# Norm factors laid over all partitions: float32 matmuls with the identity, or transposes

**Profile.** One profiled execution on the slowest core, in us unless ns is written; L12 is line 12 of the kernel. 1 busy time (PEld: TensorE's weight loads), 2 busy tenths in 40 slices (PEclk: granted clock), 3 DMA queues, 4 the chain that ended last, 5 costly groups with the idle time before them and its releaser, 6 DMA issues.

```text
span 879.0 us, 12114 instructions; the slowest of 8 cores (874.8 to 879.0 us)
## 1 busy us (share of the span) xinstructions
PE 849.3 (97%) x4676; PEld 722.6 (82%) x4676; DVE 546.3 (62%) x1009; ACT 347.5 (40%) x600; POOL 16.1 (2%) x17
## 2 busy tenths in 40 slices
PE   5999999989999999999999999999999989999998
PEld 3877787768888888888888888887767889999998
DVE  5478878888877777532577776533456855633521
ACT  5337676764444444311344443322223463311210
POOL 0000000000000000000000000000130000000000
PEclk9989999999999999999999999999999988999999
DMA  9422111123223333332223333422049738998961
GB/s 260 123 79 75 56 49 48 48 64 105 96 80 100 98 102 113 115 113 72 72 96 95 97 114 132 138 72 75 22 124 325 218 100 235 285 336 252 313 216 62
DMA packets 31688, 113.75 MB, mean 129 GB/s; under 512 B 5136, under 2 KB 5648, under 8 KB 31376
## 3 DMA queue, kind: packets, MB, share of 16 engines
q1 hardware_dynamic: 31632, 112.98, 41.3%
HBM read 111.22 MB, written 0.44 MB: 127 GB/s over the span
## 4 chain that ended last, share of the span: by engine, by line
PE 82%; DVE 10%; ACT 4%; issue 2%; DMA 1%; SPq 0%; ACTq 0%; DVEq 0%
PE psA L523 10%; PE psB L523 10%; PE psB L513 9%; PE psB L514 9%; PE psB L515 9%; PE psA L513 9%; PE psA L514 9%; PE psA L515 9%; DVE pt_lo L1551 1%; DVE neg_top L1535 1%; ACT w_hi L859 1%; DVE w_lo L1223 1%; ACT probs L1003 1%; PE psD L821 1%; PE psC L821 1%
## 5 line engine op out<-in xcount | busy, mean ns | idle before, releaser
L859 ACT CAST w_hi<-raw 128x1024 fp32r<-128x1024 f32 (+1 forms) x94 | 103.2, 1098 | 116.0 <-PE psA L515 65.9
L1223 DVE TENSOR_TENSOR w_lo<-raw,w_hi 128x1024 fp32r<-128x1024 f32 (+1 forms) x94 | 122.1, 1299 | 13.2 <-ACT w_hi L859 12.9
L513 PE MATMUL psA<-in_hi,w_hi 128*128 128x512 f32 x280 | 113.3, 405 | 10.5 <-DVE w_lo L1223 10.5
L513 PE MATMUL psB<-in_hi,w_hi 128*128 128x512 f32 x280 | 114.3, 408 | 0.4 <-issue 0.4
L515 PE MATMUL psB<-in_hi,w_lo 128*128 128x512 f32 x280 | 110.2, 394 | 0.0
L514 PE MATMUL psB<-in_lo,w_hi 128*128 128x512 f32 x280 | 110.1, 393 | 0.0
L514 PE MATMUL psA<-in_lo,w_hi 128*128 128x512 f32 x280 | 109.8, 392 | 0.0
L515 PE MATMUL psA<-in_hi,w_lo 128*128 128x512 f32 x280 | 109.7, 392 | 0.0
L1113 ACT ACTIVATE mix<-mix,vc 128x512 f32<-128x512 f32 (+1 forms) x88 | 48.8, 555 | 137.5 <-DVE mix L1266 80.6
L513 PEld LDWEIGHTS psA<-in_hi,w_hi 128*128 128x128 f32 x280 | 53.0, 189 | 21.3 <-DVE w_lo L1223 10.5
L513 PEld LDWEIGHTS psB<-in_hi,w_hi 128*128 128x128 f32 x280 | 53.2, 190 | 11.8 <-issue 1.0
(11 more groups left out here) (233 smaller groups left out, 1417.0 us busy)
## 6 DMA issues: line engine op xcount, KB each, us to landing
raw<-in_w_up SPq DMA_DIRECT2D x88, 512.0 KB, 4.1
raw<-in_w_down SPq DMA_DIRECT2D x32, 704.0 KB, 6.3
raw<-in_w_in SPq DMA_DIRECT2D x36, 512.0 KB, 6.7
raw<-in_w_out SPq DMA_DIRECT2D x16, 512.0 KB, 4.4
raw<-in_w_gate SPq DMA_DIRECT2D x16, 512.0 KB, 7.1
h<-in_x SPq DMA_DIRECT2D x4, 512.0 KB, 8.9
mix<-in_w_proj SPq DMA_DIRECT2D x2, 1024.0 KB, 8.1
mix<-mix SPq DMA_DIRECT2D x20, 64.0 KB, 2.0
```

Of the source, the lines that this page charges most:

```text
L513: nc.tensor.matmul(out, hi_w, hi, start=first, stop=False)
L859: nc.scalar.copy(w_hi[g % PARTS][:].rearrange("p k n -> p (k n)")[:, 0:n], raw[ring_of(l, s, k)][:, 0:n]).then_inc(hi_made[s].sem, 1)
L1223: nc.vector.tensor_tensor(w_lo[i][:].rearrange("p k n -> p (k n)")[:, 0:n], raw[ring_of(l, s, k)][:, 0:n], w_hi[i][:].rearrange("p k n -> ...
```

**Starting point.**

- time before, median of 3 runs: 880.14 us (879.7 to 880.99)
- profiled execution, its own time: 880.75 us
- its slowest core's span: 879.0 us (all cores 874.8 to 879.0)
- granted TensorE clock, slowest core / highest: 0.988 / 0.996
- PE busy: 849.3 us (97%)
- VectorE busy: 546.3 us (62%)
- ScalarE busy: 347.5 us (40%)
- chain that ended last: PE 82%, DVE 10%, ACT 4%, issue 2%, DMA 1%

**Reference program.**

```python
def rmsnorm(x, g):
    y = xf * lax.rsqrt(jnp.mean(xf * xf, axis=-1, keepdims=True) + EPS) * g

for i in range(DEPTH):                       # 2 layers
    z = rmsnorm(h, attn_norm_g[i]) @ w_in[i]
    q, k, v, gb, gc, u = jnp.split(z, SPLITS, axis=-1)
    q = apply_axial_rope(rmsnorm(q, q_norm_g[i]), cos, sin)
    k = apply_axial_rope(rmsnorm(k, k_norm_g[i]), cos, sin)
    o_attn = bidir_gqa(q, k, v)
    o_conv = gb * dwconv3(gc * u, mix_conv_w[i])
    mixed = concatenate([rmsnorm(o_attn, attn_out_g[i]), rmsnorm(o_conv, conv_out_g[i])])
    h = h + mixed @ w_out[i]
    f = dwconv3(rmsnorm(h, ffn_norm_g[i]) @ w_up[i], ffn_conv_w[i])
    g, up = jnp.split(f, 2, axis=-1)
    h = h + (jax.nn.silu(g) * up) @ w_down[i]
    h = h + jax.nn.sigmoid(h @ w_ple_gate[i]) * (p[i] @ w_ple_proj[i])
```

**Modification.** The factors that stand as the stationary operand (a column of reciprocals repeated 128 times, or the widened copy) and the identity as the moving operand stay the same, as do the output, the waits and the places. The operation is `nc.tensor.transpose` in place of `nc.tensor.matmul`, in the two functions that lay factors over the partitions. The kernel already has transposes of this form for the attention probabilities (L616) and for v (L589).

```diff
@@ factor_spread
                     by = f_inv[f % 2][0:rows, 2 * t:2 * t + 1].to_broadcast([rows, P])
                     if wide:
                         by = f_wide[f % 2][0:rows, t * P:(t + 1) * P]
-                    mm = nc.tensor.matmul(ps[bank][:, c0:c1], by, ident[0:rows, 0:rows], start=True, stop=True)
+                    mm = nc.tensor.transpose(ps[bank][:, c0:c1], by, ident[0:rows, 0:rows])
                 mm.then_inc(f_spread.sem, 1)
@@ queries_factor
                         by = f_wide[0][0:W_OWN, j * P:(j + 1) * P]
-                        mm = nc.tensor.matmul(ps["D"][:, j * W_OWN:(j + 1) * W_OWN], by, ident[0:W_OWN, 0:W_OWN],
-                                              start=True, stop=True)
+                        mm = nc.tensor.transpose(ps["D"][:, j * W_OWN:(j + 1) * W_OWN], by, ident[0:W_OWN, 0:W_OWN])
                     mm.then_inc(f_spread.sem, 1)
```

**Forecast.** TensorE, busy for 97% of the span, was taken to bound the kernel. Its 5.9 us less work, minus 0.9 and 0.5 us absorbed in waits, gave 4.5 us: 875.7 us, range 873.6 to 878.4 us.

**After the run.** The edit saved 0.5% of the run time.

| | before | after |
|---|---|---|
| time, median | 880.88 us (6 runs) | 876.14 us (6 runs, 875.29 to 876.59) |
| ratio | | 0.995, 95% interval 0.9939 to 0.9961 |
| slowest core's span, profiled execution | 879.0 us | 873.5 us |
| PE busy / records | 849.3 us / 4676 | 843.7 us / 4625 |

The kernel is faster by 4.7 us by the medians, by 4.4 us (3.4 to 5.4) by the ratio. (One run of before took 907.34 us, and one run each of three of the experiments 943.68 to 973.08 us; the ratios leave such slow runs out.)

What follows compares the result with a forecast made beforehand.

Steps and rivals of the forecast that it cites:

- The main cause: At 12 groups of four and 3 single blocks, transposes save TensorE 0.115 us a block, 5.9 us of work in all.
- What is absorbed: Third and fifth head factors of layer 0: 0.9 us becomes waiting; query factors of layer 1: some 0.5 us more swallowed.
- the fourth head factor: Layer 0, not named among the absorbed spreads: its group's 0.46 us counted as carried through to the end.
- the convolution factor of layer 0: Layer 0, not named separately: its group's 0.46 us counted as TensorE's own time, carried through to the end.
- The risk of the clock: One more 33 us stretch at granted clock 0.90 costs 3.3 us; two on the last core give about 882 us.

**Why the prediction was right, and which step of it was off.**

The forecast was 875.7 us, in a range of 873.6 to 878.4 us; the kernel took 876.14 us where it had taken 880.88 us. The direction, the mechanism and the size held. Two of the steps did not, and the clock was priced too high.

**The main cause** is TensorE's own time. A factor laid over the partitions by a float32 matmul with the identity is two records for each block of 128 tokens, by a transpose one; the records fell from 102 to 51. In a stream of work a group of four blocks went from 0.81 to 0.36 us from start to start. Where TensorE is the engine that everything waits for, this came off the end whole: 1.39 us for the first three groups, 0.47 us for the attention norm of layer 0, 0.96 us for the two groups behind it, and 0.46 us each for the input and key norms of layer 1. Put back as idle transposes behind the signal, so that the factors still came early, the work took back 3.3 of the 4.4 us that the change gives on cores of equal clock. 36 further idle transposes at three places in the stream cost 3.6 us, 0.11 us each at two of them.

**What is absorbed, as forecast.** The spreads of the third and fifth head factor of layer 0 and of the query factors of layer 1 were to be worth nothing, since TensorE waits right behind them. It held: the stretch with the third took 9.21 us in both kernels, the one with the fifth 130.22 and 130.32 us (129.3 us in both on cores at full clock throughout), and the kernel with transposes at these three places alone took 880.90 us, ratio 1.0002 (0.9992 to 1.0012). TensorE's wait for the next squares went from 1.7 to 2.2 us, and the wait behind the query factors from 0.7 to 1.2 us: the gain is there, as waiting. More work there is absorbed too, as long as the clock is full: with 12 further idle transposes behind each of these three spreads the kernel took 876.50 us, and on the two cores of its profile that kept full clock behind the sums of the fifth head factor they cost nothing at the third head factor, 0.2 us at the fifth and 0.4 us at the query factors, where they hold TensorE for 1.2 us each. On the six others half clock fell just there, and the stretch of the fifth took 1.7 us more, of which half clock alone makes some 0.5 us; there the work was not absorbed.

**The term that was mis-sized: the fourth head factor.** The sum counted its 0.46 us as carried through. On cores at full clock it isn't: from the fourth to the fifth head sums the shortest core took 8.46 us in both kernels, since TensorE then waits for the squares of the fifth head factor too (0.9 us before on core 2, 1.3 us after on core 4). The chain that the sum was read from is that of the slowest core, and this core ran at half clock just there, so that TensorE arrived late and no wait showed. By full-clock stretches eight groups of 0.46 us (3.7 us) and three single blocks (0.17 us for the last of them) are left, about 4.1 us instead of 4.5. On cores at half clock in this stretch the spread is worth more. On core 7 it took 1.56 us from start to start before,

```profile
56.34 1.91 PE L570 MATMUL psD<-mat,f_wide 128*128 128x128 f32 x8
57.90 0.70 PE L513 MATMUL psB<-in_hi,w_hi 128*128 128x512 f32 x1
```

and 0.70 us after, and the medians over all cores have 0.44 us for the stretch. That the sum came out near after all is in part luck with where the half clock fell.

**The step that held by another way: the convolution factor of layer 0.** The prediction had it as TensorE's time. But the job behind it waits until VectorE has used the factor to empty its bank: from start to start it comes 0.50 us behind the matmul before it, in both kernels, where 0.23 us is usual. By this wait the saving of TensorE's time alone would not have come off here (no run has it without the earlier factor); the gain of 0.46 us was whole because the factor, and with it VectorE's read, came earlier by as much. With the factor early and TensorE's work put back, the job started after 0.23 us, and 0.36 us of the gain between the convolution and the FFN sums stayed. So about 0.4 us of the 4.4 us hangs on latency. Of the rest of the 1.1 us that this kernel kept at equal clock, parts of 0.02 to 0.08 us lie in the other stretches; what lies at the fourth head factor and over layer 1 between the attention and the FFN sums can't be told from the clock, which differs there between cores.

**The risk of the clock** did not come true. The slowest core of an execution had a mean granted clock of 0.9880 after and 0.9891 before, and by the spans at 0.988 and 0.992 (874.3 and 871.7 us after) a difference of 0.001 is worth 0.65 us; so it took some 0.7 us from the gain at most. The price was set too high: one more stretch of 33 us at 0.90 was to cost 3.3 us, but on the core that had just this before, the fourth to the fifth head sums took 10.56 us where 8.46 us is full clock, 2.1 us more, as part of the loss falls into a wait. In the kernel with the work put back the clock of the slowest core was higher, 0.9916, and hid more than a microsecond of the cost. Why its half-clock stretches are shorter is not settled by these runs.

**What to carry to other kernels.**

A float32 matmul with the identity that only moves data costs two records where a transpose costs one; on an engine that is busy 97% of the span this is worth its full time at every place but those where that engine waits next. Read each place for the wait right behind it before summing, and read it on a core whose clock was full there: at half clock the slack disappears from the trace. And compare kernels that differ by half a per cent by cores of the same granted clock, since one core with 0.004 less clock ends 2.6 us later; then look where the half clock fell, stretch by stretch, since the same loss of clock cost 0.07 us ahead of a wait of TensorE and 1.0 us elsewhere.

**What the runs showed of the hardware.**

- In the profiled executions of the kernels before and after, half clock came in three places, for differing lengths and not on every core: between 49 and 65 us, behind a wait of TensorE of 1.7 or 2.2 us or the next one of 0.9 or 1.3 us (the granted clock from 45 to 70 us was 0.86, 0.93 or 1.00); between 84 and 94 us, behind a wait of 1.8 us (0.83 or 1.00); and between 705 and 750 us, behind the attention of layer 1 with several short waits (0.89, 0.92 or 1.00). The Trainium skill, "TensorE: Matmul & The Clock Gate", section "What's actually happening", says that a clock gate sets the rate by how busy the array has been recently, 1.2 or 2.4 GHz; the trace agrees with the two levels (a group of four float32 blocks took 0.81 us at one and 1.56 us on core 7 with most of it at the other).
- A transpose of a 128x128 float32 block behind others costs 0.11 us (four take 0.36 us and sixteen 1.67 us from start to start, so twelve more take 1.31 us), the same as one of the two records of a float32 matmul; the duration of its record, 0.27 us, says nothing of that.
- The same half clock costs by its place: a core with 0.93 from 45 to 70 us took 0.51 us more than one at full clock before and 0.07 us more after, as the wait that takes it up had grown; a core with 0.83 from 84 to 94 us took 1.0 us more in both.
- A wait of TensorE of 0.27 us on an emptied bank is in none of TensorE's rows of the waits; it shows as a start-to-start distance of 0.50 us where 0.23 us is usual.
